# An encoder layer: the second norm's keys by block, the last down block's banks, the early Fourier squares

### What is the reference?

```python
u = rmsnorm(h, norm1_g); q, k, v, f = split(u @ w_in)
a_out = rmsnorm(attention(rope(rmsnorm(q)), rope(rmsnorm(k)), v), attn_out_g)
f_out = rmsnorm(real(fft2(f, axes=(positions, group channels))) @ w_fmix, fourier_out_g)
h = h + concat(a_out, f_out) @ w_out                 # 2048 x 2048
u2 = rmsnorm(h, norm2_g)
gate, val = split(conv3(u2 @ w_up) + b)              # 2048 x 11264
h = h + (silu(gate) * val) @ w_down                  # 5632 x 2048
y = rmsnorm(h, final_g)
```

### Which lines change?

1. The second norm writes u2 under one key for each channel block and window, and the up products of a block name only that block's key; before, one key stood for all 16 blocks of a window. Its statistics run two units behind the products instead of one, over three buffers.
2. The last down block starts with the products of the 7 chunks that are ready, for four output blocks, and adds the eighth chunk afterwards; its outputs go over six banks instead of two, its sums of squares are one step later and have more buffers.
3. In the early Fourier tiles the sum of squares moves from ScalarE to VectorE, which first copies the tile out of PSUM. The copy's place is taken from the first of the two regions of h, which holds 6 blocks instead of 7 for that.

```diff
         def out_norm(t):
             rows = 128 if t < 8 else 1
             pout, pk = outp.pop(t)
-            ms, mskeys = mean_square(pout[:rows], pk, rows, 1024)
+            if outb[t] == 6:
+                ms, sk = stat_slot(1)
+                mskeys = stat_keys(sk)
+                dve(lambda e, src=pout: e.tensor_copy(fcp, src), pk, [("fcp", 0)])
+                pout, pk = fcp, [("fcp", 0)]
+                stt(sqj, fcp, 1.0 / 1024.0, fcp, ALU.mult, ALU.mult, pk, [("sqj", 0)] + mskeys, accum=ms)
+            else:
+                ms, mskeys = mean_square(pout[:rows], pk, rows, 1024)
             r, rkeys = rstd_from_ms(ms, mskeys, rows, 1)
             if outb[t] == 6:
                 tsc(f_n[0], pout, r[:, 0:1], None, ALU.mult, None, pk + rkeys, [("f_n", 0)])
...
         def stat_sq(dc, wi):
             c0, n = PW[wi]
-            act(sqb3[dc % 2][:, 0:n], hT[:, dc, c0:c0 + n], AF.Square, hkeys(dc, c0, n), [("sqb3", dc % 2)])
+            i = (4 * wi + dc) % 3
+            act(sqb3[i][:, 0:n], hT[:, dc, c0:c0 + n], AF.Square, hkeys(dc, c0, n), [("sqb3", i)])
...
-                hkeys(k, c0, n) + [("g2T", 0), ("rT", wi)], [("u2T", wi)])
+                hkeys(k, c0, n) + [("g2T", 0), ("rT", wi)], [("u2T", k, wi)])
...
-                    if stq:
+                    if len(stq) > 1:
                         stat_mm(*stq.pop(0))
...
-        wkeys = [[("u2T", 0)], [("u2T", 0), ("u2T", 1)], [("u2T", 1), ("u2T", 2), ("u2T", "r")]]
+        wkeys = [(0,), (0, 1), (1, 2)]
...
-                       [("wsl", si)] + wkeys[wi], [("ps", b0 + wi)])
+                       [("wsl", si)] + [("u2T", k, i) for i in wkeys[wi]] + ([("u2T", "r")] if wi == 2 else []),
+                       [("ps", b0 + wi)])
...
+            ring = (6, 7, 0, 1, 2, 3)
+            SB = (4, 5, 4)
...
+            lead = {}
+            for dc in range(4):
+                lead[dc] = next_bank()
+                w3 = wsel(dc)[1]
+                for j in range(nch - 1):
+                    sl = aslot(cbase + j)
+                    mm(ps(lead[dc], n), w3[:, j, dc * 128:(dc + 1) * 128], actT[:, sl, t0:t0 + n], j == 0, False,
+                       [("actT", sl), ("wsl", ws[0][0])], [("ps", lead[dc])])
...
             for dc in range(16):
                 si, w3 = wsel(dc)
-                bank = 6 + dacc[0] % 2
-                dacc[0] += 1
-                down_mms(ps(bank, n), bank, w3, dc, cbase, nch, t0, n, si)
+                if dc in lead:
+                    bank = lead[dc]
+                    sl = aslot(cbase + nch - 1)
+                    mm(ps(bank, n), w3[:, nch - 1, dc * 128:(dc + 1) * 128], actT[:, sl, t0:t0 + n], False, True,
+                       [("actT", sl), ("wsl", si)], [("ps", bank)])
+                else:
+                    bank = next_bank()
+                    down_mms(ps(bank, n), bank, w3, dc, cbase, nch, t0, n, si)
...
                 if dc == 0:
+                    acc_add(15)
+                if dc == 1:
                     fin0()
-                if sqq:
+                if len(sqq) > 1:
                     sq_mm()
...
-                if dc >= 1:
-                    y_part(dc - 1, 0)
+                if dc >= 2:
+                    y_part(dc - 2, 0)
...
-                m = (1, 3, 3, 3, 3, 2, 2, 0)[gi]
+                m = (2, 2, 3, 3, 3, 3, 2, 0)[gi]
```

More of the change, by code:

```diff
@@ L234, in tt, with stt @@
             return dve(lambda e: e.tensor_tensor(out, in0, in1, op), reads, writes)
-        def stt(out, in0, scalar, in1, op0, op1, reads, writes):
+        def stt(out, in0, scalar, in1, op0, op1, reads, writes, accum=None):
+            if accum is not None:
+                return dve(lambda e: e.scalar_tensor_tensor(out, in0, scalar, in1, op0, op1, accum_out=accum),
+                           reads, writes)
             return dve(lambda e: e.scalar_tensor_tensor(out, in0, scalar, in1, op0, op1), reads, writes)
@@ L929, in hkeys @@
         def hkeys(dc, c0, n):
-            nm = "hA" if dc < 7 else "hB"
+            nm = "hA" if dc < 6 else "hB"
             return [(nm, dc, w) for w, (a, m) in enumerate(SEG) if c0 < a + m and a < c0 + n]
@@ L949, in build_program @@
                 f_n = [A.alloc("f_n", o_wf, 2048, BF16)]
-                A.alloc("hA", R_F, 7 * 4104, F32)
-                load_h(range(7))
+                fcp = A.alloc("fcp", R_F + 6 * 4104, 4096, F32)
+                sqj = A.alloc("sqj", R_F + 6 * 4104 + 4096, 2048, BF16)
+                A.alloc("hA", R_F, 6 * 4104, F32)
+                load_h(range(6))
                 wx = A.alloc("wx", R_A, 16384, BF16)
@@ L1022, in stat_mm @@
                 mm(ps(b, n), ones, accb[:, c0:c0 + n], True, False, [("ones", 0), ("accb", wi)], [("ps", b)])
-            mm(ps(b, n), ones, sqb3[dc % 2][:, 0:n], False, dc == 15, [("ones", 0), ("sqb3", dc % 2)], [("ps", b)])
+            i = (4 * wi + dc) % 3
+            mm(ps(b, n), ones, sqb3[i][:, 0:n], False, dc == 15, [("ones", 0), ("sqb3", i)], [("ps", b)])
             if dc == 15:
@@ L1033, in u2_part @@
             stt(u2T[:, k, c0:c0 + n], hT[:, k, c0:c0 + n], g2T[:, k:k + 1], rT[:, c0:c0 + n], ALU.mult, ALU.mult,
-                hkeys(k, c0, n) + [("g2T", 0), ("rT", wi)], [("u2T", wi)])
+                hkeys(k, c0, n) + [("g2T", 0), ("rT", wi)], [("u2T", k, wi)])
         def u2_edges():
+            e0 = [("u2T", k, 0) for k in range(16)]
             tsc(u2T[:, :, 1025:1026], u2T[:, :, 0:1], hm[:, 0:1], None, ALU.mult, None,
-                [("u2T", 0), ("hm", 0)], [("u2T", "r")])
+                e0 + [("hm", 0)], [("u2T", "r")])
             tsc(u2T[:, :, 0:1], u2T[:, :, 0:1], hm[:, 1:2], None, ALU.mult, None,
-                [("u2T", 0), ("hm", 0)], [("u2T", 0)])
-        A.alloc("hB", R_F + 7 * 4104, 9 * 4104, F32)
-        load_h(range(7, 16))
+                e0 + [("hm", 0)], e0)
+        A.alloc("hB", R_F + 6 * 4104, 10 * 4104, F32)
+        load_h(range(6, 16))
         wacc = [0]
@@ L1072, in build_program @@
         wout_tile0(0, w)
-        o = R_A + 45136
+        o = R_A + 44800
         acc = A.alloc("acc", o, 4104, F32); o += 4104
@@ L1076, in build_program @@
         sqf = [A.alloc("sqf", o + i * 1376, 1376, F32) for i in range(2)]; o += 2752
-        sqb3 = [A.alloc("sqb3", o + i * 688, 688, BF16) for i in range(2)]; o += 1376
+        sqb3 = [A.alloc("sqb3", o + i * 688, 688, BF16) for i in range(3)]; o += 2064
         accb = A.alloc("accb", o, 2052, BF16); o += 2052
+        assert o <= R_C
         slots = [A.alloc("wsl", R_SLOT + i * 16384, 16384, BF16) for i in range(2)] + [wsl2]
@@ L1110, in u2_rest @@
         def u2_rest():
-            stat_mm(*stq.pop(0))
+            while stq:
+                stat_mm(*stq.pop(0))
             for fn_ in todo:
@@ L1204, in down_block @@
             o = R_A
-            sqd = [A.alloc("sqd", o + i * 1792, 1792, F32) for i in range(2)]; o += 3584
-            sqb = [A.alloc("sqb", o + i * 768, 768, BF16) for i in range(3)]; o += 2304
+            sqd = [A.alloc("sqd", o + i * 1792, 1792, F32) for i in range(3)]; o += 5376
+            sqb = [A.alloc("sqb", o + i * 768, 768, BF16) for i in range(4)]; o += 3072
             hg = A.alloc("hg", o, 12288, F32, "p (k t) -> p k t", t=192); o += 12288
@@ L1233, in r_of, with next_bank @@
                 n = W[wv][1]
-                act(rd[wv][:, 0:n], ps(wv, n), AF.Ln, [("ps", wv), ("epsc", 0)], [("rd", wv)], bias=epsc, scale=1.0 / D)
+                act(rd[wv][:, 0:n], ps(SB[wv], n), AF.Ln, [("ps", SB[wv]), ("epsc", 0)], [("rd", wv)], bias=epsc, scale=1.0 / D)
                 act(rd[wv][:, 0:n], rd[wv][:, 0:n], AF.Exp, [("rd", wv)], [("rd", wv)], scale=-0.5)
+            ring = (6, 7, 0, 1, 2, 3)
+            SB = (4, 5, 4)
+            def next_bank():
+                b = ring[lacc[0] % 6]
+                lacc[0] += 1
+                return b
+            lacc = [0]
             def add_h(dc0, dc1, t0, n, bank):
@@ L1243, in down_block, with acc_add @@
             t0, n = W[0]
+            lead = {}
[6 more added lines that the diff above has]
+                       [("actT", sl), ("wsl", ws[0][0])], [("ps", lead[dc])])
+            def acc_add(dc):
+                i = dc % 3
+                if dc == 0:
+                    return
+                if dc < 15:
+                    tt(accd, accd, sqd[i], ALU.add, [("accd", 0), ("sqd", i)], [("accd", 0)])
+                else:
+                    tt(accdb, accd, sqd[i], ALU.add, [("accd", 0), ("sqd", i)], [("accdb", 0)])
             for dc in range(16):
                 si, w3 = wsel(dc)
-                bank = 6 + dacc[0] % 2
-                dacc[0] += 1
-                down_mms(ps(bank, n), bank, w3, dc, cbase, nch, t0, n, si)
+                if dc in lead:
[3 more added lines that the diff above has]
+                       [("actT", sl), ("wsl", si)], [("ps", bank)])
+                else:
+                    bank = next_bank()
+                    down_mms(ps(bank, n), bank, w3, dc, cbase, nch, t0, n, si)
```

(29 more changed lines are left out.)

### Where does the old version spend its time?

The page is one execution under the profiler, slowest core; times in us unless marked ns, Lnnn a source line. Parts: engine busy times, 40 slices in busy tenths (PEclk is TensorE's granted clock), DMA queues, the critical chain, the costliest instruction groups (busy, mean ns, idle before and its releaser), DMA issues.

```text
span 1569.3 us, 25522 instructions; the slowest of 8 cores (1562.6 to 1569.3 us)
## 1 busy us (share of the span) xinstructions
PE 1480.9 (94%) x10139; PEld 882.0 (56%) x10139; DVE 716.9 (46%) x1011; ACT 462.8 (29%) x808; POOL 70.6 (5%) x97
## 2 busy tenths in 40 slices
PE   5889899999989997999999999999999999999886
PEld 2334444555669664666654566664466665456534
DVE  2166467544545547444442244443234443224457
ACT  3266450466873322222210022220012221002234
POOL 1111110000000000000000000000000000000000
PEclk9899999999999999999999999999999999999999
DMA  9877215300606733354244643524636342563305
GB/s 212 173 172 178 65 35 110 54 1 1 149 2 156 129 54 54 55 83 79 50 72 78 101 77 63 86 41 81 104 66 100 54 78 44 94 108 54 54 24 192
DMA packets 44118, 132.79 MB, mean 85 GB/s; under 512 B 3809, under 2 KB 15074, under 8 KB 43874
## 3 DMA queue, kind: packets, MB, share of 16 engines
q0 software_dynamic: 23856, 90.44, 35.2%
q1 hardware_dynamic: 19858, 39.67, 8.1%
q10 hardware_dynamic: 288, 1.05, 0.4%
HBM read 213.21 MB, written 8.39 MB: 141 GB/s over the span
## 4 chain that ended last, share of the span: by engine, by line
PE 84%; DVE 6%; DMA 4%; issue 3%; ACT 2%; DVEq 0%; SPq 0%; ACTq 0%; POOL 0%; POOLq 0%
PE psum L212 84%; DVE arena L234 2%; DVE arena L237 2%; DMA arena<-xT_own 2%; ACT arena L228 2%; DMA arena<-xT_oth 1%; DMA arena<-rope 1%; PE psum L216 1%; DVE arena L248 0%; DVE arena L253 0%; DVEq L1364 0%; SPq L256 0%; DVEq L172 0%; DVE arena L241 0%; ACTq L1364 0%
## 5 line engine op out<-in xcount | busy, mean ns | idle before, releaser
L212 PE MATMUL psum<-arena 128*128 128x344 bf16 (+8 forms) x9897 | 1473.0, 309 | 75.5 <-DVE arena L234 21.7
L212 PEld LDWEIGHTS psum<-arena 128*128 128x128 bf16 x9897 | 867.5, 98 | 662.9 <-issue 125.3
L237 DVE SCALAR_TENSOR_TENSOR arena<-psum,arena 128x1026 f32<-128x1026 f32 (+2 forms) x216 | 250.4, 1166 | 353.4 <-ACT arena L228 333.4
L228 ACT ACTIVATE arena<-psum,arena 128x1026 f32<-128x1026 f32 (+5 forms) x128 | 131.0, 1026 | 764.3 <-PE psum L212 763.5
L234 DVE TENSOR_TENSOR arena<-psum,arena 128x512 f32<-128x512 f32 (+8 forms) x266 | 165.9, 627 | 290.5 <-PE psum L212 225.0
L228 ACT ACTIVATE arena<-arena 128x4 f32<-128x4 f32 (+16 forms) x286 | 157.5, 564 | 207.3 <-DVE arena L234 151.1
L228 ACT ACTIVATE arena<-psum 128x1024 bf16<-128x1024 f32 (+5 forms) x276 | 175.3, 671 | 124.8 <-PE psum L212 84.2
L234 DVE TENSOR_TENSOR arena<-arena 128x256 f32<-128x256 f32 (+12 forms) x265 | 170.3, 672 | 53.2 <-ACT arena L228 28.9
L237 DVE SCALAR_TENSOR_TENSOR arena<-arena 128x512 bf16<-128x512 f32 (+6 forms) x97 | 58.6, 614 | 8.1 <-ACT arena L228 1.9
L241 DVE TENSOR_SCALAR arena<-arena 128x1024 bf16<-128x1024 f32 (+5 forms) x46 | 30.9, 691 | 63.6 <-DMA arena<-xT_own 38.2
L253 DVE CAST arena<-psum 128x512 bf16<-128x512 f32 (+1 forms) x37 | 26.2, 710 | 48.9 <-PE psum L212 47.1
(11 more groups left out here) (20 smaller groups left out, 7.6 us busy)
## 6 DMA issues: line engine op xcount, KB each, us to landing
arena<-wup POOLq DMA_DIRECT2D x22, 2048.0 KB, 16.4
arena<-wdn POOLq DMA_DIRECT2D x12, 1536.0 KB, 12.6
arena<-xT_nat SPq DMA_DIRECT2D x16, 513.0 KB, 11.9
arena<-win POOLq DMA_DIRECT2D x4, 2048.0 KB, 24.7
arena<-xT_oth SPq DMA_DIRECT2D x16, 512.0 KB, 4.6
arena<-wout POOLq DMA_DIRECT2D x4, 2048.0 KB, 22.7
arena<-xT_own SPq DMA_DIRECT2D x14, 513.0 KB, 10.6
y<-arena SPq DMA_DIRECT2D x12, 384.0 KB, 3.2
```

Source lines behind the costliest of these rows:

```text
L212: return S_.op("pe", lambda e: e.matmul(out, lhsT, rhs, start=start, stop=stop, skip_group_check=skip), reads, writes)
L228: return S_.op("act", lambda e: e.activation(out, in_, func, **kw), reads, writes)
L237: return dve(lambda e: e.scalar_tensor_tensor(out, in0, scalar, in1, op0, op1), reads, writes)
```

### How long did it take before?

| what | before |
|---|---|
| time, median of 3 | 1570.0 us (1569.42 to 1570.69) |
| the profiled execution: its time, span of its slowest core | 1570.86 us, 1569.3 us |
| TensorE busy | 1480.9 us (94%) |
| VectorE busy | 716.9 us (46%) |
| ScalarE busy | 462.8 us (29%) |
| chain that ended last | TensorE 84%, VectorE 6%, DMA 4%, no visible wait 3%, ScalarE 2% |

### Faster or slower?

The kernel now needs 0.99% less time.

The changed kernel takes 1555.38 us (median of four executions; before 1569.71 us beside it). The ratio is 0.9901, 95% interval 0.9882 to 0.992, so it is 15.5 us faster (12.6 to 18.5 us). The profiled execution took 1555.87 us, its slowest core (core 2, as before) 1554.3 us.

A forecast was written before the change was run, and what follows sets the result against it. Three stretches change, each with its own limit: TensorE's waits and two banks in the last block, u2 parts at the second norm, ScalarE's queue in attention. 1570.0 - 15 - 3.3 + 5 = 1556.7 us; predicted 1557, range 1550 to 1563.

The forecast's parts named there:

- Last down block: Last down block: early products remove TensorE's 4.36 us wait and six banks close up the groups; 15 us gained in all.
- By stages: Last down block: first stage 34.2 us to 23.9 us for 128 products, second about 5 us shorter, third keeps its length.
- The rival: Last block's stages held by VectorE, not banks: only 4 us back, each early tile costing 3 us, about 1574 us; slower 0.03.
- Second norm: Second norm: products follow the u2 parts, convolution starts 4.7 us sooner, VectorE's parts perhaps 1.4 us later; net gain 3.3 us.
- the price of a part: Second norm: VectorE makes each of the sixteen u2 parts of the last window at 0.67 us.
- Attention: Early Fourier tiles: ScalarE's logarithm waits for VectorE's copy and square, about 1.23 us each; 5 us lost over four tiles.
- the waits: Attention: TensorE, already idle 0.79 us, waits some 1.25 us longer at each of four tiles.
- The three terms: Whole kernel: last down block 15 us gained, second norm 3.3 us gained, attention 5 us lost.

### Why was the prediction right in sum, and where its terms were off?

The forecast was 1557 us and 1555.4 us was measured. The main cause of the gain is the last down block: it became 16.4 us shorter, and with that block alone put back the ratio to the kernel before was 1.0012 (0.9993 to 1.003), which is no difference. The rest of the change gains 9.9 us up to the first convolution of the up products and loses about as much again: 7.3 us in attention and 1.7 us in a slow restart of the up products.

- **Last down block, forecast 15 us, measured 16.4 us.** The mechanism was right: products of the ready chunks run ahead of the wait for the last chunk, and six banks instead of two let the groups of products follow without waiting for an add. Without the early products the block took 5.7 us more: the wait was 4.36 us again instead of 0.38 us, and the products behind it were slower. The six banks and the later squares together are the other 10.7 us: the groups of the first stage came every 1.51 us instead of 1.99 us, and VectorE now waits 0.36 us for each of them, so that TensorE sets the pace. By stages the forecast had 10.3, about 5 and 0 us; core 2 shows 11.0, 6.0 and -0.5 us. The rival, that VectorE would hold these stages, did not come true: its two adds per group are 1.2 us of a 1.5 us round.
- **Second norm, forecast 3.3 us, measured 9.9 us up to the first convolution.** This term was mis-sized because one gain was left out of it. The forecast let the convolution start 4.7 us sooner, since the products follow the parts of u2, and let VectorE's parts start 1.4 us later, since the statistics run later. In the traces (medians of eight cores) the time from the last part to the first convolution fell by 4.2 us (4.9 to 0.7 us), and the parts start 2.7 us later: 1.5 us net for the two. The other 8.4 us are the run of VectorE's 48 parts and 7 adds, 26.6 us instead of 35.0 us, for which the forecast had no term. The step that failed is the price of a part: 0.67 us was taken as fixed, but one instruction is 0.57 us long, and the 0.68 us from one start to the next held a wait of VectorE for its own previous part. All parts of a window wrote under one key, and the scheduler sets a semaphore wait for a second write under the same key, on the same engine too. With a key per block the parts start 0.48 us apart. Putting that wait back, and nothing else, cost 8.25 us. Making the products wait for whole windows again, with the keys of the writes left apart, cost 3.6 us. That the statistics cause the later start was not tested alone.
- **The slow restart, 1.7 us lost, not in the forecast.** Seven cores of the changed kernel had it in the first products behind the first convolutions, with the same waits as the eighth. With the early squares put back on ScalarE one core of eight had it, with the logarithm recorded later three. Its cause is open.
- **Attention, forecast 5 us lost, measured 7.3 us lost.** The mechanism was right: the square left ScalarE, but the logarithm that needs it stayed in place in ScalarE's queue, so the exponentials behind it waited for a copy and a square of 1.23 us each on VectorE. Recording the logarithm three pairs of score products later, with the squares still on VectorE, brought the stretch from 56.23 us to 48.57 us and the kernel to 1546.76 us. Mis-sized were the waits, 1.25 us more for each tile: on core 2, where the stretch grew by 8.6 us, TensorE waited 2.18, 2.40, 3.38 and 4.14 us instead of 0.79, 0.76, 0.93 and 3.28 us, 6.3 us more in all. Its products also took 2.0 us longer (40.55 us busy instead of 38.59 us), at a granted clock of 0.88 instead of 0.93 over the stretch. The forecast had left the clock out.
- **The sum.** The three terms gave -13.3 us, the stretches give -17.4 us. That the forecast lies within 2 us of the time is in part luck: the gains at the second norm and in the last block were too small by 6.6 and 1.4 us, the losses too small by 2.3 and 1.7 us, and the time of the slowest core moved 2 us less than the sum of medians, because core 2 lost more than the others in attention and in front of it.

What stays open: by time the squares on VectorE cost 11.0 us (ratios 0.9901 and 0.9831, each with about 0.002 either way), by the stretch 7.3 us. The two profiled executions differ by 10.0 us on their slowest cores, and 9.6 us of that lie in this stretch: it took 57.7 us on core 2 with the squares on VectorE (56.1 to 59.2 us over the cores), and 48.1 us on core 0 with them back on ScalarE. Both of these cores had the slow restart, so it is no part of that difference. Why some cores pay more in this stretch is not shown.

### What carries over to other kernels?

Give every independent write its own key: a name shared by neighbours makes an engine wait for itself. A merged row of a timeline hides such a wait, since its time divided by its count (0.67 us here) is not the length of one instruction (0.57 us); the groups with their mean length and idle time show it as an engine that waits for its own line. The overlap that the wait forbids (0.09 us here) shows only when it has gone. When work is moved to another engine, look at what stays in the first engine's queue and needs it: moving the square without moving the logarithm lost 7.3 us, and recording the logarithm later gave it back. At the end of a stage, products whose operands are ready and free banks to hold them are worth the wait plus the slow products behind it (here 5.7 us for 4.36 us of wait).

### What did the runs show of the hardware that was not expected?

- A run of VectorE instructions of which each waits for the one before on the same engine is slower than the same run without these waits: parts of 339 to 344 columns started 0.68 us apart with the wait and 0.48 us apart without it, at the same length of 0.57 us, in the same kernel otherwise. The Trainium skill, page "VectorE: DVE Perf Modes", section "The DRAIN you can't avoid", says that the pause behind each instruction cannot be skipped by chaining operations without semaphores, and reports eight copies that took the same time either way; it also says that a next operation which is not held starts earlier. The trace agrees with the last of these and not with the first: here leaving out the wait was worth 8.25 us in 48 parts, and the measurement decides.
- The same pause of 2.20 us in front of the second pair of up products was followed by the full clock on all eight cores before the change (granted 1.00, that is 2.4 GHz), and on seven of eight after it by a lower one (0.64 from 625.2 to 630.0 on core 2, partly at 2.4 and partly at 1.2 GHz), which cost 1.66 us. Before the change TensorE had waited 5.58 us and then run its 32 products without a pause; after it, it had followed VectorE's parts with gaps of 0.18 us and then paused. But that does not decide it: core 7 of the changed kernel had the same gaps and the same pause and kept the full clock (0.147 us for each product), and so did seven of eight cores with the early squares put back on ScalarE. What decides is not shown.
